# Two constants of a static instruction planner: the assumed time for cache pages to land, in a hybrid decoder step

## The edit

`PAGE_US` is the time that the planner assumes for 8 pages to come through the DMA, `PAGE_LAG` the time from the release of a half until its loads begin to count, and `PACE` the least mean distance of cache units. Only these constants of the planner differ; the loads, the ring and all instructions other than their order (and the banks that follow from it) are as before.

```diff
-PAGE_US, PAGE_LAG, PACE = 6.0, 3.6, 6.4
+PAGE_US, PAGE_LAG, PACE = 5.75, 2.0, 6.4
```

## What the kernel has to compute

```python
proj = rmsnorm(x, ln1_g) @ w_in                       # q | k | v | u, 512 columns each
# prompt: causal differential attention over its own 1024 tokens
# decode: the same over the cache
past_k = cache_k[l, page_table].reshape(n_dec, past_len, 2 * N_HEADS, HEAD_DIM)
past_v = cache_v[l, page_table].reshape(n_dec, past_len, N_HEADS, V_DIM)
a = p[:, :, 0] - lam * p[:, :, 1]                     # two softmaxes per head
o = jnp.einsum('bhqk,bkhe->bqhe', a, v)
x = x + jnp.concatenate([attn, s5_mix(u, ...)], axis=-1) @ w_out
x = x + hier_moe(rmsnorm(x, ln2_g), ...)              # top 2 of 8 experts in the best of 4 groups
```

## The kernel as it stood

| what | value |
|---|---|
| median of 3 runs | 1614.49 us |
| lowest, highest | 1613.51, 1620.26 us |
| profiled execution | 1614.49 us |
| its span | 1612.3 us |
| TensorE matmul busy | 1318.7 us (82%) |
| VectorE, ScalarE, GpSimd busy | 515.3, 250.8, 203.6 us |
| DMA | 467.51 MB, 290 GB/s over the span |
| chain that ended last | PE 62%, DMA 13%, SPq 8%, DVE 7% |
| mean TensorE clock granted | 0.902 |

### Its profile

How to read it: one execution, slowest core, us unless ns; L and a number is a source line. 1 busy time by engine, 2 the same in 40 slices (tenths; PEclk the granted TensorE clock), 3 DMA queues, 4 the chain that set the end, 5 groups by cost and what they waited for, 6 DMA issues and landing times.

```text
span 1612.3 us, 22029 instructions
## 1 busy us (share of the span) xinstructions
PE 1318.7 (82%) x6908; PEld 644.3 (40%) x6908; DVE 515.3 (32%) x1331; ACT 250.8 (16%) x472; POOL 203.6 (13%) x329
## 2 busy tenths in 40 slices
PE   4898898999878777898768999954359999999960
PEld 2433454544334335445444343411224444444420
DVE  1441344442364444454421111101511111111118
ACT  2100111121122222232211000000001111111112
POOL 1112204132102000000010000001011001010015
PEclk9899999999989888998979989976569999999985
DMA  9599979888878967997996877984439999999927
GB/s 360 208 349 352 323 262 310 300 261 291 259 261 290 335 228 231 336 320 262 326 340 230 292 274 253 327 278 162 170 127 339 368 370 372 365 368 362 370 96 272
DMA packets 187745, 467.51 MB, mean 290 GB/s; under 512 B 23177, under 2 KB 23561, under 8 KB 179090
## 3 DMA queue, kind: packets, MB, share of 16 engines
q1 hardware_dynamic: 163602, 386.02, 68.2%
q0 software_dynamic: 19456, 63.66, 11.1%
q10 hardware_dynamic: 4608, 16.78, 2.5%
HBM read 422.97 MB, written 42.22 MB: 289 GB/s over the span
## 4 chain that ended last, share of the span: by engine, by line
PE 62%; DMA 13%; SPq 8%; DVE 7%; issue 5%; DVEq 2%; ACT 1%; POOL 1%; ACTq 0%; POOLq 0%; PEldq 0%
PE WA L1671 45%; PE SC L1671 10%; SPq L476 6%; DMA ring<-in_cacheK 5%; DMA ring<-in_cacheV 5%; PE OD L1671 4%; PE WA L2014 2%; DMA arena<-in_x_s 1%; SPq L465 1%; DVE arena L1640 1%; DVE arena L1653 1%; DMA xm<-in_xT 1%; DVE st L1084 1%; PE WA L1772 1%; DVEq L1642 0%
## 5 line engine op out<-in xcount | busy, mean ns | idle before, releaser
L1671 PE MATMUL WA<-arena,xm 128*128 128x512 f32 (+2 forms) x1024 | 432.8, 621 | 14.1 <-DVEq L1185 6.6
L1671 PE MATMUL WA<-arena 128*128 128x128 f32 (+10 forms) x1188 | 245.5, 400 | 47.5 <-issue 20.1
L1671 PEld LDWEIGHTS WA<-arena,xm 128*128 128x128 f32 (+1 forms) x1024 | 172.9, 186 | 232.4 <-issue 226.0
L1671 PEld LDWEIGHTS WA<-arena 128*128 128x128 f32 (+2 forms) x1188 | 151.7, 205 | 133.5 <-issue 98.6
L1671 PE MATMUL SC<-ring,sall 128*32 128x512 f32 x1024 | 141.6, 678 | 55.6 <-DMA ring<-in_cacheV 37.6
L1615 DVE SCALAR_TENSOR_TENSOR arena<-arena,WA 128x256 f32<-128x256 f32 x32 | 13.5, 421 | 298.8 <-ACT arena L912 298.8
L1671 PE MATMUL OD<-ring,qpad 128*32 128x256 f32 x1024 | 71.9, 428 | 23.5 <-DMA ring<-in_cacheK 23.5
L1671 PE MATMUL WA<-xm,arena 128*128 128x512 f32 x192 | 89.8, 616 | 0.4 <-PE SC L1671 0.2
L1671 PEld LDWEIGHTS SC<-ring,sall 128*32 128x32 f32 x1024 | 29.1, 117 | 140.3 <-issue 75.1
L538 POOL TENSOR_TENSOR st<-st,consts 128x1 f32<-128x1 f32 (+1 forms) x17 | 13.1, 772 | 519.2 <-DVEq L1118 318.9
L789 ACT ACTIVATE arena<-WA,st 128x128 f32<-128x128 f32 (+7 forms) x64 | 47.4, 740 | 159.1 <-DVEq L1088 159.1
(11 more groups left out here) (334 smaller groups left out, 1218.0 us busy)
## 6 DMA issues: line engine op xcount, KB each, us to landing
ring<-in_cacheK SPq DMA_DIRECT2D x512, 256.0 KB, 4.7
ring<-in_cacheV SPq DMA_DIRECT2D x512, 256.0 KB, 4.6
arena<-in_w_gu SPq DMA_DIRECT2D x16, 2048.0 KB, 11.0
arena<-in_w_dn SPq DMA_DIRECT2D x16, 1024.0 KB, 13.5
xm<-in_w_gu SPq DMA_DIRECT2D x8, 2048.0 KB, 11.2
ring<-in_w_gu SPq DMA_DIRECT2D x8, 2048.0 KB, 11.3
y_scratch<-arena ACTq DMA_DIRECT2D x32, 512.0 KB, 11.1
arena<-in_w_in SPq DMA_DIRECT2D x32, 256.0 KB, 10.2
```

The lines of the kernel that those rows point to most:

```text
L1671: return pe.matmul(out, lhsT, rhs, start=first, stop=last, **kw)
```

## Expected

Nothing alone was taken to bound the decode part; the fixed order of TensorE's units acts. About 27 us less from the filled tail and 15 us of new waits gave about 12 us less: 1602 us, range 1570 to 1636.

## On the chip

Change in run time: +0.69%.

| | before | the change |
|---|---|---|
| median of 20 runs each | 1608.58 us | 1620.5 us |
| lowest, highest | 1601.07, 1620.26 us | 1612.59, 1626.34 us |
| ratio, 95% interval | | 1.0069 (1.005 to 1.0089) |
| first traced execution | 1614.49 us | 1610.36 us |
| its TensorE busy time, mean granted clock | 1318.7 us, 0.902 | 1311.4 us, 0.905 |

The change makes the kernel 0.7% slower. One execution differs from the next by some 10 us, and the first traced pair lies at the wrong ends of the two spreads.

What follows compares the result with a forecast made beforehand.

Steps and rivals of the forecast that it cites:

- The new constants let one dense piece stand between two cache units, and the stream ends earlier: Decode order on TensorE: landing sum 8.05 instead of 9.9 us, so one dense piece is enough and cache units come earlier.
- The lonely tail is filled, 27 us less: Last six cache units, after 1062 us: dense work replaces about 21 us of waits and some 6 us of slow running.
- New waits, 0.6 us in some 25 turns, 15 us: Cache stream: turns with one dense piece come 0.6 us before real landing at 9.93 us, 15 us of new waits.
- the 61 us of waits: TensorE's existing waits for pages in the kernel before, 61 us, beside which the 15 us of new waits were set.
- 6 us for slow matmuls in the tail: Last six cache units: they ran at up to 3.64 us where 1.92 us is usual, some 6 us more.
- The other side, 1635 us: Early DMA already full, K pages later, waits hold up dense work; 60 turns at 0.6 us, double waits; slower, chance 0.26.

Runs made afterwards that it cites:

- the traces near the medians: The kernel before and the change, each traced once more unaltered: 1608.28 and 1620.34 us, each within 1 us of its median.

## Afterwards

### Why the prediction was wrong

The forecast was 12 us less, the result 11.9 us more (1608.6 to 1620.5 us).

- **"The new constants let one dense piece stand between two cache units, and the stream ends earlier": right.** The last V unit ended at 1070 us instead of 1098 in the traces near the medians.
- **"The lonely tail is filled, 27 us less": right in mechanism, sized too small.** The tail is the last six cache units, which the old order left almost without dense work between them. TensorE's idle time other than for pages fell by 38 us up to the expert layer (174.3 to 136.2 us), and page waits in the last 60 us of the stream fell from 17.7 to 6.3 us. With pages of half the size, which land earlier under either plan, the new order was 20.5 us faster than the old (1526.6 against 1547.1 us).
- **"New waits, 0.6 us in some 25 turns, 15 us": this step failed.** Page waits ahead of the tail grew by 50 us (43.0 to 93.4 us), and by 39 us in all (60.7 to 99.7 us). There were 9 more of them, not 25, but the average wait grew from 1.7 to 2.7 us. The prediction gave every fill of a ring half (8 pages) the 9.93 us from release to landing that it read at one place. That is about the median (10.1 us before, 9.8 us after), but over a tenth of the fills took more than 14 us, and one took 21.9 us where 6 MB of weights and inputs were loaded beside it. Those long fills had been there before; the old plan granted at least 9.9 us, and its second dense piece covered part of them. The new constants grant as little as 8.05 us, less than any of the fills took. The 25 turns rested on no row, and the 61 us of waits to which they were added left out 7.7 us of other waits for K (68.8 us in all).
- **What the sum left out: the clock outside the tail.** It counted 6 us for slow matmuls in the tail, and there the clock did rise (from 0.68 to 0.94 between 1060 and 1130 us), but nothing for slow matmuls elsewhere. Idle time as a whole came out even (235.0 and 235.9 us); the 12 us are nearly all busy time, 945.4 to 956.1 us for as many matmuls. The granted clock fell from 0.92 to 0.86 between 330 and 600 us and from 0.94 to 0.88 between 860 and 1060 us, and TensorE was busy at half clock (1.2 instead of 2.4 GHz) for 193.3 instead of 166.3 us. A cache unit behind a 10.18 us wait took 3.56 us instead of 1.92. The page "TensorE: Matmul & The Clock Gate" of the Trainium skill, section "HAM oscillation — how this bites in real kernels", describes matmul bursts that each start cold (at the lower clock) because a DMA wait stands before each. The trace agrees at that wait (3.56 against 1.92 us).
- **The other side, 1635 us, named the kind of loss:** pages late, each wait holding up the dense work behind it. Its size, 60 turns of 0.6 us and double waits, was not what came, and it did not name the clock either; that 1620.5 us lies near it is in part luck.

The main cause of the slowdown is that the plan now asks for pages before DMA can have brought them: it grants as little as 8.05 us where the shortest of all fills took 8.3 us. The 39 us of added waiting for pages eat all the idle time that the better order removes, and what is left is the lower clock, about 11 us more. That the pages are the cause is shown by halving their bytes, which turns +11.9 into -20.5 us. The clock is shown less firmly. No run changed it alone, and the 11 us stand on one pair of traces; in another pair, in which the change ran faster than in all its 20 timed executions, its busy time was 5 us less than before (942.3 against 947.3 us). Over all executions the mean granted clock was 0.900 with the change (25 executions) and 0.904 before (42).

Half of the change already brings the gain: with the new constants from the 65th cache unit on alone the kernel took 1589.4 us, 18.3 us less than before, and with them up to the 64th alone 1597.0 us, 10.8 us less. The first of these has 84.0 us of page waits and yet the least busy time, 931.2 us; so more waiting for pages does not always cost clock, and why the whole change loses so much of it is open.

### What to carry to other kernels

A landing time that a static order relies on has to hold for nearly all fills, not for the typical one: read it as release to landing of the same buffer, over the whole stream, and look at the longest tenth (here over 14 us, against a median near 10). An assumption that is too short turns slack into waits at the head of a fixed queue, which hold up everything behind them and may cost clock as well. In this kernel the tail needed to be filled only once: tightening the order in either half of the stream brought the last buffer off the end, and keeping the slack in the other half was faster than tightening both.

### What the hardware showed that was not expected

- DMA moved 409 and 406 GB/s in 10 and 12 us stretches with weights, inputs and pages together, yet the eight pages of a half took 21.9 us to land.
- Busy time up to the expert layer differs between the traces almost by the clock alone: it ran from 931.2 to 956.1 us in six traces with full pages, while busy time at full clock plus half of that at half clock stayed between 859.5 and 862.3 us.
- The spread between executions is smaller with half pages: 1601 to 1620 us in 20 executions with full pages, 1545.8 to 1547.9 us in 4 with half pages under the same plan. The first pair of traces alone would have given the wrong sign here.
